# A hybrid attention and convolution step on eight cores: the keys' squares summed by one float32 product, and the steps around the scores listed at other places

## The chip, the cores and the metric

One Trainium2 chip, all eight cores, one launch. A time is in device microseconds of the slowest core. Each core runs the same program on its own rows; no core waits for another.

## The reference, cut to what matters

```python
q, k, v, f_logit, g_a, glu_in, g_b, m_a, m_b = split(h @ w_in)     # h = adaLN(RMSNorm(x))
q = rmsnorm(q.reshape(B, T, 8, 128), q_g)
k = rmsnorm(k.reshape(B, T, 8, 128), k_g)                          # the sum of squares changed here
s = q @ k.T * 128**-0.5 + F_q - F_k                                # F: running sum of log forget gates
y_a = (softmax(masked s) @ v) * silu(g_a)
u = ga_lin * sigmoid(ga_gate)
y_b = silu(layernorm(depthwise_conv31(u))) * silu(g_b)
merged = sigmoid(m_a) * (y_a @ w_oa) + sigmoid(m_b) * (y_b @ w_ob)
x = x + gate * (merged @ w_out)
```

512 frames of a new stream and 64 frames of a running one with 1024 cached rows, width 2048, 8 heads of 128, everything in float32. New keys, values, forget logs and the convolution's last rows are outputs too.

## The kernel before

Seven cores hold 74 frames of the prompt each, the eighth the 64 sample frames. Every core reads all weights: 192 MB in all go through one DMA queue that SP issues, as a stream of 338 pieces of 128 x 1024 float32 (512 KB). A ring `w_raw` of twelve slots takes them: SP issues the load of piece n when piece n-12 is used up (L577). Products are made of two parts. ACT writes the high half of a piece (`w_hi`, type fp32r, L724, a ring of eight), DVE subtracts it from the piece (`w_lo`, L937, in place), and TensorE makes three fp32r passes (high x high, high x low, low x high). A plain float32 product is not split.

The stream is a list (`make_plan`). Positions 0 to 79 are the adaLN weights and the first heads' keys and values. From 80 on there are chunks of the other projections (`chunk`, 6 passes of 512 columns at L1493 to a piece), keys and values of heads 3 to 7 (`kv`, 24 passes at L1474, two pieces to a matrix), and `gate` pieces, which only DVE reads (L950). Positions 94 to 209 follow a pattern of seven: two chunk pieces, gate, two chunk pieces, gate, one `kv` piece. From 210 on there are merge gates `ma`, `mb`, then `pa`, `pb`, `out`.

All other work is laid beside this stream by hand. The same function writes for TensorE, ACT, DVE and SP which step (`stage`) stands at which position. An engine walks its list in order: at position n TensorE multiplies piece n and then does its steps of n; ACT and DVE do their steps of n and then split pieces ahead, up to n+8 (`AHEAD`), DVE also the gate piece n+4; SP does its steps of n after it has issued the load of piece n+12. `begins(us, n)` is the first position that begins at least so long after n ends by the planner's busy times, `follows(us, n)` the first that ends so long after n begins. Semaphores make each step right wherever it stands; the position only sets what it may hold up.

One head t goes through these steps:
- `keep_kv` (ACT, L843) takes the key or value out of PSUM into `kv_raw`, a ring of three heads.
- `k_square` (ACT, L854 and L855) squares the key twice, into float32 `sq` and fp32r `sq_hi`; `k_square_low` (DVE, L1126) subtracts them; `k_sum` (TensorE, L1386 and L1387) sums both over the 128 partitions by a product with ones, in PSUM bank 7; `k_root` (ACT) and `k_norm` (DVE, L1133) scale the key into `kn`; `k_join` (DVE, L1139) adds cached keys; `store_k` and `store_v` (SP) write outputs.
- `scores` (TensorE, L1404 to L1407), `score_max` (DVE, L1143), `exp` (ACT, L870), `turn_probs` (TensorE, L1414), `turned_probs` (ACT, L878 to L880), `values` (TensorE, L1426, bank 7 too), `attend` (DVE, L1167). Scores and turned probabilities share PSUM banks, so the next scores wait for `turned_probs`. `k_sum` waits until `attend` has read the values listed before it (`VALUES_BEFORE_SUM`).
- `past_k` and `past_v` (SP, L597 and L601) load the next head's cached rows, after `scores` and `values`; `k_join` and `v_tok` (DVE, L1152) wait for their landing.

`turn` (TensorE, L1339 to L1359) transposes values (`v`), queries (`q`), the convolution's input (`u`) and its gate (`gb`) in one PSUM bank. Each turn waits until the turn before it has been read: of `v` by `v_tok`, of `q` by `q_cols` (ACT), of `u` by `conv_in` (DVE), of `gb` by `gate_cols` (ACT). The convolution itself runs on GpSimd (L694, L700) from 273 to 365 us and from 386 to 475 us.

Of the kernel before, what the change touches and what calls it, by code (L numbers as in the profile page):

```python
# [25 lines left out]
F32 = mybir.dt.float32  # L26
# [5 lines left out]
P = 128  # L32
# [63 lines left out]
def make_plan():  # L96
# [92 lines left out]
    for name, c in [u[1:3] for u in stream if u[0] == "chunk" and u[3] == 0]:  # L189
        n = where["chunk", name, c, PIECES - 1]  # L190
        if name == "q":
            at("act", n + 1, "q_square", c)
            n = begins(1, n)
            at("dve", n, "q_sums", c)
            n = begins(1, n)
            at("act", n, "q_root", c)
            at("dve", n, "q_norm", c)
            n = follows(10, n)
            pe(n, 0.3, "turn", "q", c)
            at("act", n + 1, "q_cols", c)  # L200
            queries[c] = follows(2.5, n + 1)
        if name == "ga":
            at("act", n + 1, "sigmoid", "ga", c)
            at("dve", begins(2.5, n), "attn_gate", c)
            gated[c] = begins(2.5, n)
        if name == "gg":
            at("act", n + 1, "sigmoid", "gg", c)
            at("dve", n + 1, "glu", c)
            n = follows(8.5, n + 1)
            pe(n, 0.3, "turn", "u", c)  # L210
            at("dve", n + 1, "conv_in", c)
            at("act", n + 2, "conv_tail", c)
            if c:
                at("sp", n + 3, "store_conv", c)
        if name == "gb":
            at("act", n + 1, "sigmoid", "gb", c)
            n = begins(2.5, n)
            at("dve", n, "conv_gate", c)
            n = follows(4, n)
            pe(n, 0.3, "turn", "gb", c)  # L220
            at("act", n + 1, "gate_cols", c)
        if name in ("ma", "mb"):
            at("act", n + 1, "merge_gate", name, c)
# [13 lines left out]
    for t in range(H):  # L237
        n = max(squares, kept.get((t, 0), first))
        at("act", n, "k_square", t)
        at("dve", start, "select", t)  # L240
        n = begins(2.5 if t else 0.6, n - 1)
        at("dve", n, "k_square_low", t)
        n = follows(7 if t else 2.4, n)
        pe(n, 0.5, "k_sum", t)
        at("act", n + 1, "k_root", t)
        n = max(begins(3, n), start)
        at("dve", n, "k_norm", t)
        squares = n + 1
        keep(t + HEADS0, 0, n)
        n = begins(0.5, n)  # L250
        at("dve", n, "k_join", t)
        at("sp", n + 2, "store_k", t)
        at("sp", max(kept.get((t, 1), first), n), "store_v", t)
        b = max(follows(6 if t else 3, n), queries[t // HC], bias, follows(2, d + 1))
        pe(b, 2.3, "scores", t)
        at("sp", b + 1, "past_k", t + 1)
        at("dve", b + 1, "score_max", t)
        e = begins(2, b)
        at("act", e, "exp", t)
        n = max(begins(0, b) if t else first + 12, kept.get((t, 1), first), begins(5, d))  # L260
        for m in chunk_turns:
            if m <= n < follows(4.5, m):
                n = follows(4.5, m)
        pe(n, 0.5, "turn", "v", t)
        at("dve", n + 1, "v_tok", t)
        keep(t + HEADS0, 1, n + 1)
        n = max(follows(6, e), n + 1)
        pe(n, 0.6, "turn_probs", t)
        at("act", n + 1, "turned_probs", t)
        at("dve", n + 1, "probs_inverse", t)  # L270
        d = max(follows(8, n + 1), gated[t // HC])
        pe(d, 2.0, "values", t)
        at("sp", d + 1, "past_v", t + 1)
        at("dve", d + 1, "attend", t)
        start = b + 1

    n = max(follows(3, d + 1), where["chunk", "ma", 0, 0])
    pe(n, 0.5, "turn_attended")
    at("act", n + 1, "attended_high")
    at("dve", begins(1, n), "attended_low")  # L280
    n = where["chunk", "ma", 2, 1]
# [77 lines left out]
def build(nc, a, o):  # L359
    ctx = ExitStack()  # L360
    with ctx:
# [43 lines left out]
        ones = sb("ones", [P, P])  # L405
        ones_r = sb("ones_r", [P, P], F32R)
        ident = sb("ident", [P, P])
# [77 lines left out]
        sq = place("sq", [P, WIN], kn_at + 4 * WIN)  # L485
        sq_lo = place("sq_lo", [P, WIN], kn_at + 4 * WIN, F32R)
        sq_hi = sb("sq_hi", [P, WIN], F32R)
        sq_c = place("sq_c", [P, H, OWN], kn_at)
# [5 lines left out]
        def sem(name):  # L494
# [24 lines left out]
        k_logged, q_logged, x_logged, ln_logged = sem("k_logged"), sem("q_logged"), sem("x_logged"), sem("ln_logged")  # L519
        sq_ready, sq_lo_ready, ss_done, root_ready, k_normed, kn_ready = (  # L520
            sem(n) for n in ("sq_ready", "sq_lo_ready", "ss_done", "root_ready", "k_normed", "kn_ready"))
        kv_kept, sel_ready, past_landed, pastv_landed = sem("kv_kept"), sem("sel_ready"), sem("past_landed"), sem("pastv_landed")
# [135 lines left out]
        def _(pool):  # L658
# [6 lines left out]
            pool.memset(pick[:], 0.0).then_inc(padded, 1)  # L665
            pool.memset(ones_r[:].bitcast(F32), 1.0).then_inc(zeroed, 1)
            pool.memset(g_rows[:].bitcast(F32), 0.0).then_inc(zeroed, 1)
            pool.wait_ge(pool_step, 4)
            pool.wait_ge(padded, 2)
            pool.wait_ge(zeroed, 2)  # L670
            for quarter in range(4):
# [37 lines left out]
        def _(act):  # L709
# [37 lines left out]

            act.wait_ge(zeroed, 2)
            act.wait_ge(gp_done, 1)
# [25 lines left out]
            def stage(what, *arg):  # L775
# [68 lines left out]
                if what == "k_square":  # L844
# [9 lines left out]
                    act.activation(sq[:], kv_raw[:, t % HEADS0, 0], ACT.Square).then_inc(sq_ready, 1)  # L854
                    act.activation(sq_hi[:], kv_raw[:, t % HEADS0, 0], ACT.Square).then_inc(sq_ready, 1)  # L855
                if what == "k_root":
# [67 lines left out]
        def _(dve):  # L924
# [124 lines left out]
            def stage(what, *arg):  # L1049
# [68 lines left out]
                if what == "select":  # L1118
# [3 lines left out]
                    dve.tensor_scalar(sel[:], ones[:, 0:OWN], sel_col[:, t:t + 1], None, ALU.mult).then_inc(sel_ready, 1)  # L1122
                if what == "k_square_low":
                    t, = arg
                    dve.wait_ge(sq_ready, 2 * t + 2)
                    dve.tensor_tensor(sq_lo[:], sq[:], sq_hi[:].bitcast(F32), ALU.subtract).then_inc(sq_lo_ready, 1)  # L1126
                if what == "k_norm":
# [109 lines left out]
        def _(pe):  # L1237
# [127 lines left out]
            def stage(what, *arg):  # L1365
# [10 lines left out]
                if what == "k_sum":  # L1376

                    t, = arg
                    pe.wait_ge(sq_lo_ready, t + 1)
                    if t == 0:  # L1380
                        pe.wait_ge(f_rows_ready, 1)
                    else:
                        pe.wait_ge(k_logged, t)
                    if VALUES_BEFORE_SUM[t]:
                        pe.wait_ge(attended, VALUES_BEFORE_SUM[t])
                    pe.matmul(ps[:, B_SS], ones_r[:], sq_hi[:], start=True, stop=False)  # L1386
                    pe.matmul(ps[:, B_SS], ones_r[:], sq_lo[:], start=False, stop=True).then_inc(ss_done, 1)  # L1387
                if what == "scores":
# [266 lines left out]
```

## Time and profile before

| | us |
|---|---|
| median of 3 runs | 633.09 (632.55 to 633.29) |
| the profiled execution | 636.94 |
| its span on the slowest core (core 6) | 635.2 |
| spans of the eight cores | 628.3 to 635.2 |
| TensorE busy / DVE / ACT / GpSimd, core 6 | 590.5 / 469.9 / 368.0 / 184.2 |
| DMA: 192.53 MB, share of the 16 engines in the one queue | 95.2% |
| the chain that ended last: TensorE / DMA / DVE | 58% / 27% / 5% |

A busy TensorE in this table counts the modelled ends of pipelined matmuls; the spacing of their starts in the order of time tells its real pace. The DMA share tells whether the weight stream rests.

### The profile page before, as it was taken

What the parts mean: (1) busy time and instruction counts of PE and PEld (TensorE: products, weight loads), DVE (VectorE), ACT (ScalarE), POOL (GpSimd) and SP (SyncE); (2) the same over time, 40 slices, a digit from 0 to 9 for tenths busy, and PEclk for the clock granted to TensorE, in tenths of its full rate; (3) what the DMA queues carried; (4) which work ended last, traced back from release to release, by engine and by line L of the source; (5) the groups of instructions that cost most, each with busy time, mean ns of one, the idle gap of its engine ahead of it and who ended that gap; (6) DMA issues with size and microseconds to landing.
All of it is one profiled execution on the core that took longest, in us unless ns stands there. A gap on an engine that the chain in (4) does not pass through costs nothing.

```text
span 635.2 us, 8514 instructions; the slowest of 8 cores (628.3 to 635.2 us)
## 1 busy us (share of the span) xinstructions
PE 590.5 (93%) x3142; PEld 398.2 (63%) x3142; DVE 469.9 (74%) x496; ACT 368.0 (58%) x467; POOL 184.2 (29%) x147
## 2 busy tenths in 40 slices
PE   5359999999999999989999999999999989899986
PEld 4135666667576777757777777776566656556553
DVE  2523333337688867779799986997999978989884
ACT  4423333337657646563754574864966996676762
POOL 2000000000000000089999806999970001100000
PEclk9679999999999999989999999999999989899999
DMA  8999999999999999998999999979999999999993
GB/s 216 316 335 317 328 334 322 329 332 326 322 309 304 227 336 300 308 276 269 281 300 304 322 292 275 333 256 240 327 318 327 338 317 326 309 332 325 338 334 125
DMA packets 56937, 192.53 MB, mean 303 GB/s; under 512 B 9966, under 2 KB 10350, under 8 KB 56383
## 3 DMA queue, kind: packets, MB, share of 16 engines
q1 hardware_dynamic: 56896, 191.99, 95.2%
q8 instruction: 25, 0.41, 0.3%
q14 instruction: 16, 0.13, 0.1%
HBM read 190.62 MB, written 1.34 MB: 302 GB/s over the span
## 4 chain that ended last, share of the span: by engine, by line
PE 58%; DMA 27%; DVE 5%; SPq 4%; ACT 3%; issue 2%; ACTq 0%; DVEq 0%
PE ps L1493 23%; DMA w_raw<-in_w 22%; PE ps L1474 13%; PE ps L1300 5%; DMA past_k<-in_past_k 5%; PE ps L1510 5%; DVE w_lo L937 4%; PE ps L1426 3%; PE ps L1407 2%; PE ps L1524 2%; SPq L628 2%; ACT w_hi L724 2%; PE ps L1271 1%; SPq L577 1%; ACT L715 1%
## 5 line engine op out<-in xcount | busy, mean ns | idle before, releaser
L937 DVE TENSOR_TENSOR w_lo<-w_raw,w_hi 128x1024 fp32r<-128x1024 f32 (+1 forms) x240 | 317.7, 1355 | 73.3 <-ACT w_hi L724 71.8
L724 ACT ACTIVATE w_hi<-w_raw 128x1024 fp32r<-128x1024 f32 (+1 forms) x240 | 245.6, 1048 | 139.3 <-DMA w_raw<-in_w 92.4
L694 POOL TENSOR_TENSOR taps<-ext,conv_w 128x296 f32<-128x296 f32 x62 | 78.4, 1267 | 292.9 <-DVE ext L1108 288.4
L1493 PE MATMUL ps<-w_hi,h_hi 128*74 128x512 f32 (+1 forms) x288 | 117.1, 406 | 3.1 <-DVE w_lo L937 3.0
L1493 PE MATMUL ps<-w_lo,h_hi 128*74 128x512 f32 (+1 forms) x288 | 114.1, 396 | 0.0
L1493 PE MATMUL ps<-w_hi,h_lo 128*74 128x512 f32 (+1 forms) x288 | 113.9, 395 | 0.0
L700 POOL TENSOR_TENSOR acc<-taps,acc 128x296 f32<-128x296 f32 x58 | 94.1, 1623 | 0.0
L1493 PEld LDWEIGHTS ps<-w_hi,h_hi 128*74 128x74 f32 (+1 forms) x288 | 43.3, 150 | 28.5 <-DVE w_lo L937 7.7
L1493 PEld LDWEIGHTS ps<-w_lo,h_hi 128*74 128x74 f32 (+1 forms) x288 | 43.3, 150 | 24.1 <-issue 1.1
L1474 PE MATMUL ps<-h_hi,w_hi 128*128 128x512 f32 x144 | 56.7, 394 | 0.0
L1493 PEld LDWEIGHTS ps<-w_hi,h_lo 128*74 128x74 f32 (+1 forms) x288 | 43.5, 151 | 20.4 <-issue 0.7
L1474 PE MATMUL ps<-h_hi,w_lo 128*128 128x512 f32 x144 | 56.2, 390 | 0.0
L1474 PE MATMUL ps<-h_lo,w_hi 128*128 128x512 f32 x144 | 56.1, 390 | 0.0
L1300 PE MATMUL ps<-h_hi,w_hi 128*128 128x512 f32 x112 | 46.0, 411 | 0.0
L950 DVE SCALAR_TENSOR_TENSOR gate_acc<-w_raw,c_silu,gate_acc 128x1024 f32<-128x1024 f32 x30 | 44.6, 1488 | 0.0
L1271 PE MATMUL ps<-w_raw,c_pad 128*32 128x256 f32 x512 | 36.1, 406 | 8.7 <-DMA w_raw<-in_w 8.6
L1300 PE MATMUL ps<-h_hi,w_lo 128*128 128x512 f32 x112 | 43.9, 392 | 0.0
L1300 PE MATMUL ps<-h_lo,w_hi 128*128 128x512 f32 x112 | 43.8, 391 | 0.0
L979 DVE TENSOR_TENSOR h_lo<-x_t,h_hi 128x512 fp32r<-128x512 f32 x16 | 11.0, 689 | 35.1 <-PE ps L1310 32.7
L762 ACT ACTIVATE x_t<-x_t,shift_s,scale_c 128x448 f32<-128x448 f32 x16 | 12.1, 755 | 39.5 <-DVE scale_c L1001 39.5
L1271 PEld LDWEIGHTS ps<-w_raw,c_pad 128*32 128x32 f32 x512 | 15.1, 116 | 28.8 <-DMA w_raw<-in_w 16.5
L1474 PEld LDWEIGHTS ps<-h_hi,w_hi 128*128 128x128 f32 x144 | 27.1, 188 | 5.8
(196 smaller groups left out, 745.3 us busy)
## 6 DMA issues: line engine op xcount, KB each, us to landing
w_raw<-in_w SPq DMA_DIRECT2D x322, 512.0 KB, 10.2
w_raw<-in_w_kv SPq DMA_DIRECT2D x16, 448.0 KB, 12.3
past_v<-in_past_v SPq DMA_DIRECT2D x8, 576.0 KB, 7.3
x_t<-in_x SPq DMA_DIRECT2D x4, 1024.0 KB, 12.4
past_k<-in_past_k SPq DMA_DIRECT2D x8, 512.0 KB, 10.2
x_own<-in_x_own SPq DMA_DIRECT2D x4, 128.0 KB
out_y<-y_out SPq DMA_DIRECT2D x4, 128.0 KB
ext<-in_state SPq DMA_DIRECT2D x1, 416.0 KB, 10.9
```

Source lines behind the costliest of these rows:

```text
L628: sp.dma_start(dst[:], a[name]).then_inc(const_in, 16)
L694: pool.tensor_tensor(taps[:, w % 2], ext[:, four, w:w + OWN], conv_w[:, four, w:w + 1].broadcast_to([P, HC, OWN]), ALU.mult).then_inc(conv ...
L700: pool.tensor_tensor(acc[:] if w < W else cv[:, four], taps[:, (w - 1) % 2], acc[:] if w > 1 else conv_w[:, four, W:W + 1].broadcast_to([P ...
L724: act.activation(w_hi[:, s % PARTS, 0:w], w_raw[:, n % RING, 0:w], ACT.Copy).then_inc(hi_ready, 1)
L937: dve.tensor_tensor(w_lo[:, n % RING, 0:w], w_raw[:, n % RING, 0:w], w_hi[:, s % PARTS, 0:w].bitcast(F32), ALU.subtract).then_inc(lo_ready, 1)
L950: ins = dve.scalar_tensor_tensor(out=dst, in0=w_raw[:, n % RING], scalar=c_silu[:, k:k + 1], in1=dst, op0=ALU.mult, op1=ALU.add)
L1271: mm = pe.matmul(ps[TC * j:TC * (j + 1), B_SS, 0:2 * P], c_pad[:, CK * q + kk], w_raw[:, n % RING, 2 * P * j:2 * P * (j + 1)], start=(q == ...
L1300: mm = pe.matmul(ps[:, j], w[:, P * j:P * (j + 1)], x[:, k], start=(k == 0 and m == 0), stop=(k == KT - 1 and m == 2))
L1426: mm = pe.matmul(ps[0:OWN, B_AV, 0:P], p_t[0:n, j], v_tok[:, j] if j < ST else past_v[0:n, j - ST], start=(j == 0), stop=(j == KEY_T - 1))
L1474: mm = pe.matmul(ps[:, B_KV], w[:, P * kk:P * (kk + 1)], x[:, k], start=(k == 0 and m == 0), stop=(k == KT - 1 and m == 2))
L1493: mm = pe.matmul(ps[0:WIN - first, chunk_bank(name, c)], x[:, k, first:WIN], w[:, CW * kk:CW * (kk + 1)], start=(k == 0 and m == 0), stop= ...
L1510: mm = pe.matmul(ps[0:OWN, 2 * (j % 2) + b], x[:, k], w[:, CW * kk:CW * (kk + 1)], start=(k == 0 and m == 0), stop=(k == H - 1 and m == 2))
```

## The change

The square of the keys is written once, in float32, and summed by one plain float32 product with `ones`; `sq_hi`, `sq_lo`, `ones_r`, the subtraction and its semaphore go. The planner changes the places of steps. The positions that come out, with the same stream (TensorE unless named; before, then after):

| step | before | after |
|---|---|---|
| scores of heads 0 to 7 | 101 117 131 145 159 173 187 215 | 105 120 133 148 162 176 189 214 |
| score_max (DVE) | 102 118 132 146 160 174 188 216 | 107 122 135 150 164 178 191 216 |
| turn_probs | 108 123 137 151 165 179 193 222 | 115 129 143 157 171 185 199 222 |
| values | 115 129 143 157 171 185 199 229 | 122 136 150 164 178 192 204 229 |
| attend (DVE) | 116 130 144 158 172 186 200 230 | 123 137 151 165 179 193 205 230 |
| turn of v | 92 120 136 148 162 176 192 216 | 92 128 142 156 170 184 198 215 |
| v_tok (DVE) | 93 121 137 149 163 177 193 217 | 93 129 143 157 171 185 199 216 |
| k_square (ACT) | 81 88 103 119 133 147 173 201 | 81 90 109 124 137 152 173 201 |
| k_sum | 83 94 109 124 137 152 178 205 | 83 94 115 129 143 157 178 204 |
| k_norm (DVE) | 87 102 118 132 146 160 181 209 | 87 106 121 134 149 163 183 208 |
| k_join (DVE) | 89 104 120 134 148 162 183 211 | 89 113 128 141 156 170 185 210 |
| past_k of heads 1 to 7 (SP) | 102 118 132 146 160 174 188 | 106 121 134 149 163 177 190 |
| past_v of heads 1 to 7 (SP) | 116 130 144 158 172 186 200 | 123 137 151 165 179 193 205 |
| store_k (SP) | 91 106 122 136 150 164 185 213 | 91 115 130 143 158 172 187 212 |
| q_root (ACT), q_norm (DVE), turn of q, chunk 0 | 92 92 96 | 95 97 102 |
| the same, chunk 1 | 146 146 152 | 149 151 157 |
| conv_tail (ACT) of 2 chunks / store_conv (SP) | 135 191 / 192 | 138 194 / 192 |
| attended_high (ACT), attended_low (DVE) | 233 234 | 235 236 |

At 157 TensorE's steps stand in the order turn of q, turn_probs 3, k_sum 5; at 178 and 204 values stand before k_sum. The other turns (`u` at 133 and 189, `gb` at 203 and 213), glu, gates and the sigmoids keep their places.

```diff
@@ make_plan, queries
             n = begins(1, n)
             at("dve", n, "q_sums", c)
+            n = begins(3, n)
+            at("act", n, "q_root", c)
             n = begins(1, n)
-            at("act", n, "q_root", c)
             at("dve", n, "q_norm", c)
-            n = follows(10, n)
+            n = follows(8, n)
             pe(n, 0.3, "turn", "q", c)
@@ convolution
-            at("act", n + 2, "conv_tail", c)
+            at("act", n + 5, "conv_tail", c)
@@ heads
         n = begins(2.5 if t else 0.6, n - 1)
-        at("dve", n, "k_square_low", t)
         n = follows(7 if t else 2.4, n)
-        pe(n, 0.5, "k_sum", t)
+        pe(n, 0.9, "k_sum", t)
         at("act", n + 1, "k_root", t)
         n = max(begins(3, n), start)
         at("dve", n, "k_norm", t)
-        squares = n + 1
+        squares = n + 3
         keep(t + HEADS0, 0, n)
-        n = begins(0.5, n)
+        n = max(begins(0.5, n), start + 7 if t else 0)
         at("dve", n, "k_join", t)
         at("sp", n + 2, "store_k", t)
         at("sp", max(kept.get((t, 1), first), n), "store_v", t)
-        b = max(follows(6 if t else 3, n), queries[t // HC], bias, follows(2, d + 1))
+        b = max(follows(6 if t else 3, n), queries[t // HC], bias, follows(4, p + 1) if t else 0)
         pe(b, 2.3, "scores", t)
         at("sp", b + 1, "past_k", t + 1)
-        at("dve", b + 1, "score_max", t)
-        e = begins(2, b)
+        at("dve", b + 2, "score_max", t)
+        e = begins(3, b)
         at("act", e, "exp", t)
@@
         pe(n, 0.6, "turn_probs", t)
+        p = n
@@ after the heads
-    at("act", n + 1, "attended_high")
-    at("dve", begins(1, n), "attended_low")
+    at("act", n + 3, "attended_high")
+    at("dve", begins(1, n + 2), "attended_low")
@@ ScalarE, k_square
                     act.activation(sq[:], kv_raw[:, t % HEADS0, 0], ACT.Square).then_inc(sq_ready, 1)
-                    act.activation(sq_hi[:], kv_raw[:, t % HEADS0, 0], ACT.Square).then_inc(sq_ready, 1)
@@ VectorE
-                if what == "k_square_low":
-                    t, = arg
-                    dve.wait_ge(sq_ready, 2 * t + 2)
-                    dve.tensor_tensor(sq_lo[:], sq[:], sq_hi[:].bitcast(F32), ALU.subtract).then_inc(sq_lo_ready, 1)
@@ TensorE, k_sum
-                    pe.wait_ge(sq_lo_ready, t + 1)
+                    pe.wait_ge(sq_ready, t + 1)
...
-                    pe.matmul(ps[:, B_SS], ones_r[:], sq_hi[:], start=True, stop=False)
-                    pe.matmul(ps[:, B_SS], ones_r[:], sq_lo[:], start=False, stop=True).then_inc(ss_done, 1)
+                    pe.matmul(ps[:, B_SS], ones[:], sq[:], start=True, stop=True).then_inc(ss_done, 1)
```

On GpSimd the memset of `ones_r` goes, and two waits count one memset less.

## Rows read from the trace of the kernel before

**Rows 1.** the cores: span and granted clock

```profile
core 6: 635.2 us, clock 0.979
core 7: 628.3 us, clock 0.984
```

**Rows 2.** three stretches; columns: busy us of each engine (instructions), PEclk, DMA share, GB/s

```profile
290.00:300.00 10.00, 10.00 (x52) 6.26 (x51) 9.82 (x12) 2.21 (x4) 9.77 (x7) 1.00 0.70 235
...
410.00:430.00 20.00, 20.00 (x92) 14.85 (x91) 18.26 (x13) 12.86 (x15) 19.45 (x15) 1.00 0.70 250
430.00:620.00 190.00, 181.70 (x800) 110.56 (x799) 169.29 (x150) 139.42 (x158) 47.20 (x32) 0.98 1.00 321
```

**Rows 3.** waits of TensorE, 150 to 430 us: total, times, longest

```profile
PE ps L1386 <- DVE sq_lo L1126: 3.9, 3, 2.4
```

**Rows 4.** the same on core 0

```profile
PE ps L1386 <- DVE sq_lo L1126: 2.8, 2, 1.6
```

**Rows 5.** order of time on TensorE, 277 us: start, length, instruction, idle before

```profile
277.28 0.50 PE L1386 MATMUL ps<-sq_hi,ones_r 128*128 128x512 f32 x1 [2.36 <-DVE sq_lo L1126]
...
277.90 0.63 PE L1493 MATMUL ps<-w_hi,h_hi 128*74 128x512 f32 x1
```

**Rows 6.** groups by form: busy us, mean ns of one, idle before

```profile
L700 POOL TENSOR_TENSOR acc<-taps,acc 128x296 f32<-128x296 f32 x58 | 94.1, 1623 | 0.0
...
L1126 DVE TENSOR_TENSOR sq_lo<-sq,sq_hi 128x512 fp32r<-128x512 f32 x8 | 6.6, 825 | 0.1
...
L1152 DVE TENSOR_TENSOR v_tok<-ps,past_v 128x512 f32<-128x512 f32 x8 | 5.4, 680 | 0.2 <-DVE nat L1083 0.2
...
L1167 DVE SCALAR_TENSOR_TENSOR y_a<-ps,stat_inv,y_a 74x128 f32<-74x128 f32 x8 | 2.7, 338 | 0.2 <-DVEq L1117 0.2
```

**Rows 7.** order of time on ACT, 163 us

```profile
163.73 0.64 ACT L854 ACTIVATE sq<-kv_raw 128x512 f32<-128x512 f32 x1
```

**Rows 8.** waits of all engines: total, times, longest

```profile
DVE kn L1139 <- DMA past_k<-in_past_k: 11.9, 4, 3.7
```

**Rows 9.** order of time on TensorE, 362 us

```profile
362.26 0.40 PE L1386 MATMUL ps<-sq_hi,ones_r 128*128 128x512 f32 x1
...
362.72 0.39 PE L1493 MATMUL ps<-w_hi,h_hi 128*104 128x512 f32 x1
```

**Rows 10.** the chain that ended last, in order of time: start, length, work

```profile
310.12 2.77 PE ps L1493 x12
312.89 5.45 PE ps L1474 x24
318.33 2.11 PE ps L1426 x18
...
552.63 0.86 PE ps L1445 x2
```

**Rows 11.** order of time on TensorE, 308 us

```profile
308.29 0.40 PE L1493 MATMUL ps<-w_lo,h_hi 128*74 128x512 f32 x1
```

**Rows 12.** order of time on ACT, 317 us

```profile
317.25 1.06 ACT L724 ACTIVATE w_hi<-w_raw 128x1024 fp32r<-128x1024 f32 x1 [1.58 <-DMA w_raw<-in_w]
```

**Rows 13.** order of time on DVE, 317 to 325 us

```profile
317.69 5.25 DVE L937 TENSOR_TENSOR w_lo<-w_raw,w_hi 128x1024 fp32r<-128x1024 f32 x3
322.86 1.71 DVE L950 SCALAR_TENSOR_TENSOR gate_acc<-w_raw,c_silu,gate_acc 128x1024 f32<-128x1024 f32 x1
```

**Rows 14.** what TensorE waited for ahead of L1358: us, times

```profile
  DVE v_tok L1152: 0.5, 1
```

**Rows 15.** order of time on TensorE, 353 and 356 us

```profile
353.51 0.46 PE L1493 MATMUL ps<-w_hi,h_hi 128*104 128x512 f32 x1
...
356.35 0.60 PE L1353 MATMUL ps<-ident,kv_raw 128*128 128x128 f32 x4
```

**Rows 16.** order of time on ACT, 363 us

```profile
362.96 1.06 ACT L724 ACTIVATE w_hi<-w_raw 128x1024 fp32r<-128x1024 f32 x1 [2.19 <-DMA w_raw<-in_w]
```

**Rows 17.** order of time on DVE, 365 us

```profile
365.04 1.21 DVE L937 TENSOR_TENSOR w_lo<-w_raw,w_hi 128x1024 fp32r<-128x1024 f32 x1
```

More of the change, by code:

```diff
@@ L405, in build @@
         ones = sb("ones", [P, P])
-        ones_r = sb("ones_r", [P, P], F32R)
         ident = sb("ident", [P, P])
@@ L485, in build @@
         sq = place("sq", [P, WIN], kn_at + 4 * WIN)
-        sq_lo = place("sq_lo", [P, WIN], kn_at + 4 * WIN, F32R)
-        sq_hi = sb("sq_hi", [P, WIN], F32R)
         sq_c = place("sq_c", [P, H, OWN], kn_at)
@@ L519, in build @@
         k_logged, q_logged, x_logged, ln_logged = sem("k_logged"), sem("q_logged"), sem("x_logged"), sem("ln_logged")
-        sq_ready, sq_lo_ready, ss_done, root_ready, k_normed, kn_ready = (
-            sem(n) for n in ("sq_ready", "sq_lo_ready", "ss_done", "root_ready", "k_normed", "kn_ready"))
+        sq_ready, ss_done, root_ready, k_normed, kn_ready = (
+            sem(n) for n in ("sq_ready", "ss_done", "root_ready", "k_normed", "kn_ready"))
         kv_kept, sel_ready, past_landed, pastv_landed = sem("kv_kept"), sem("sel_ready"), sem("past_landed"), sem("pastv_landed")
@@ L665, in _ @@
             pool.memset(pick[:], 0.0).then_inc(padded, 1)
-            pool.memset(ones_r[:].bitcast(F32), 1.0).then_inc(zeroed, 1)
             pool.memset(g_rows[:].bitcast(F32), 0.0).then_inc(zeroed, 1)
@@ L669, in _ @@
             pool.wait_ge(padded, 2)
-            pool.wait_ge(zeroed, 2)
+            pool.wait_ge(zeroed, 1)
             for quarter in range(4):
@@ L746, in _ @@
             act.activation(wf[:, :, 0:H], wf_in[:], ACT.Copy).then_inc(wf_ready, 1)
-            act.wait_ge(zeroed, 2)
+            act.wait_ge(zeroed, 1)
             act.wait_ge(gp_done, 1)
```

## The prediction

> **What bounds the kernel now.** I read the cores first, then the busy time and the DMA share by stretch, then what TensorE waited for, and last the orders of time around the steps that move. The cores end up to seven microseconds apart [rows 1]. The stretches show two regimes [rows 2]. From 430 to 620 us the DMA share is 1.00: the weight stream never rests, and the end is set by the time at which it leaves 430. Before that it rests, most around 295 (share 0.70) and from 410 to 430 (0.70), because a load may be issued only when the piece twelve places earlier is used up. So TensorE paces the kernel until its last K/V piece (position 209, near 427), and a microsecond that it gains or loses before that point moves the end by a microsecond. Of waits, TensorE has one kind there: L1386, the sum of the keys' squares, waits for the low half of the squares, 3.9 us in three waits on the slowest core [rows 3], 2.8 us on core 0 [rows 4]. The longest, 2.36 us, is followed by eight matmuls of 0.63 us each [rows 5] where the like take 0.39 at the full clock [rows 9]; they start 0.2 us further apart, the clock having fallen to its lower level for them: 8 x 0.2 = 1.6 us more. All else up to 430 is matmuls back to back.
>
> **The low half goes.** Eight subtractions of 0.83 us leave DVE [rows 6] and eight squarings leave ACT; none is on the path by itself, they free their engines. With them goes TensorE's wait: the square of head 0 is written from 163.7 us on [rows 7], and TensorE asks for it near 168.7, so it will not wait. The others waited behind a DVE that stood at the join of the former head for past_k (11.9 us in four waits [rows 8]); the join now comes seven places after the load may be issued, not two, and the square waits only for ACT. I take the full -3.9 and the clock's -1.6: **-5.5 us** on the profiled core. A core without the clock loss gets -2 to -3.
>
> **The product itself.** Two fp32r passes go, one plain fp32 product comes. From the start of L1386 to the next matmul is 0.46 us (362.26 to 362.72), and 0.57 us where it had waited; I take 0.50 [rows 9]. A plain fp32 product of 512 columns is L1445: 0.86 us for its two instructions [rows 10]. 8 x (0.87 - 0.50) = **+3.0 us** (2.4 to 3.3), on TensorE, with nothing over it. The Trainium skill, page "FP8 and Floating Point Precision", section "TensorE Precision Notes", says true fp32 is four passes through the array; at 0.23 us a pass (12 passes in 2.77 us [rows 10]) that is 0.92 us, and the term would be 3.4. It speaks against this change, and the row bears it out.
>
> **The moved steps.** Each engine walks one list in order. DVE and ACT at position n first do the steps listed at n, then split piece up to n+8, and the load of that piece was issued when TensorE was through with n-4. So a step at n on DVE cannot run before that piece's landing, which near the end of the K/V pieces is later than TensorE is at n. I went through each wait of TensorE on a step of DVE or ACT in the new order; worked out from the planner's rules, most keep 1 to 5 us of room. Three don't.
>
> (a) *Turn of q, second chunk.* It moves from 152 to 157, and the turn of v of head 3 from 148 to 156. A turn waits until the one before is read: q at 157 waits for v_tok of head 3, which is now a DVE step at 157, behind the split of piece 164 and the gate of 160. Count from the end of piece 152 (308.5 [rows 11]), when load 164 is issued. TensorE: pieces 154 and 155 2.77 and a K/V piece 5.45 [rows 10], the turn of v 0.4 (356.35 to the next matmul at 356.71 [rows 15]): at the turn of q 8.7 us later. DVE: ACT's split of 164 begins at 317.25 (8.7 after) and ends at 9.8 [rows 12]; then w_lo 1.7, gate 1.7 [rows 13], v_tok 0.7 [rows 6]: 13.9. TensorE stands **5.2 us** (13.9 less 8.7). Bounds: in the trace DVE itself came to this point at 324.5, behind a queue that began with the past_k wait, which makes 16.7 and a stall of 8.0; a landing 3 us earlier with DVE at the 1.2 us of a quiet w_lo [rows 17] makes 1.3. The same wait exists already, 0.5 us once [rows 14]. So long a stall should also drop the clock, as 2.36 us did: +1.6 (0 to 2). **+6.8 us.** The Trainium skill, page "SBUF — State Buffer", section "SBUF: two separate sides", calls the port that DVE shares with GpSimd an exclusive lock, the loser blocking for the whole instruction; a w_lo and a gate could then each lose up to 1.6 us, the GpSimd add [rows 6], and the stall would be up to 2.3 us longer. The row of w_lo during the convolution shows 1.7 us against the quiet 1.2, half a microsecond and not 1.6, so I keep the row.
>
> (b) *k_sum 6 behind values 4.* Both now stand at 178, sum behind values. They share a PSUM bank, so the sum waits until DVE has read the values (`attend` 4, at 179, behind the split of 186). Scores 5, which the new order puts three places later, end at 353.5 [rows 15]; with them counted either way TensorE then needs two pieces 2.77, K/V 5.45 and values 2.11 [rows 10] and is at the sum at 363.8. ACT's split of 186 begins at 362.96 [rows 16], DVE's ends at 366.2 [rows 17], plus 0.34 [rows 6]: 2.7 us late; DVE has one subtraction less in front, so I take **+2.5 us**. Bounds 0.6, the drain and `attend` alone, to 2.9.
>
> (c) *k_sum 7 behind values 6*, both at 204. DVE is less behind there, the split of 211 is done before the values: drain plus 0.34 plus two signals, **+0.6 us** (0.5 to 1.5).
>
> (d) *The rest.* Scores come 3 places later (2 or 4 in some heads), values 7, v turns 6 to 8; exp, score_max, select and k_norm follow. turn u at 133 behind v_tok 1 at 129, scores 2 at 133 behind turned_probs 1 at 130, and scores 6 at 189 behind the join at 185 have under 1 us of room: **+0.5 us** (0 to 3). SP: past_k and past_v loads follow their scores and values, so they are issued as late as these and nothing waits longer on them; store_k of heads 2 and 4 is issued only four or five places ahead of the k_norm that waits for its end, so DVE may stand 1 to 4 us there, under TensorE's lead of 6 us or more of split pieces; if that lead is gone, it costs as much. store_conv waits at SP place 192 for conv_tail, now at ACT place 194: some 5 us in which loads 205 to 207 queue behind it. TensorE reaches them about 10 us after, so I cost it at nothing; if that cover is gone, 1 to 2 us. Later attended_high, attended_low and the memset that goes lie beside a full DMA stream: 0.
>
> **Sum.** -5.5 + 3.0 + 6.8 + 2.5 + 0.6 + 0.5 = +7.9 us against the profiled execution's own 636.94 (span 635.2 and 1.7 around it): 644.8. The median of the runs, 633.09, lies 3.9 lower, so its slowest core cannot have carried the 5.5; I give it 2.5, near core 0's waits without the clock. +13.4 - 2.5 = +10.9: **644 us**, 1.7% slower. What is late next: the K/V stretch as before, then the stream from 430 on, moved as a whole.
>
> **Rivals.**
> 1. *The turn of q is not held* (v_tok lands in time because the DVE is freed of 6.6 us and the past_k waits): 644 - 6.8 = 637; with the other two at their low ends 635. For it: DVE had lost 3 us to past_k just ahead. Against: the landing alone (8.7 us) is as long as TensorE's whole way. 0.13.
> 2. *Faster.* The waits for the low half are the only TensorE waits in the stage; if all of them go with the clock loss in ordinary runs too, and (a) to (d) find cover, then -5.5 + 3.0 = 630.6. It decides at the point where v_tok and both `attend` are done before TensorE arrives, and where more than 3.0 us of waits stood on the slowest core. 0.05.
> 3. *Nothing to be seen*: waits removed equal the product's 3.0, stalls small: 633. 0.05.
> 4. *DVE falls behind.* New waits on k_stored come when the convolution on GpSimd stretches w_lo to 1.7; split pieces run out and TensorE waits again, 3 to 5 us over the forecast: 648. Against: it loses 6.6 us of work. 0.12.
> The rest, 0.65, is the forecast.
>
> **Numbers.** About 0.2% is what a measurement of this kernel can tell. Forecast 644; it and rivals 1 and 4 with the bounds give 636 to 650. Faster 0.05, same 0.05, slower 0.90.
>
> **What would show it.** Right: L1386's successor waits for nothing at heads 0 to 5; L1358's second q group waits some 5 us for v_tok near 315 to 320, with a lower clock after it; two waits on L1167 at the sums of heads 6 and 7; the DMA share falls below 0.8 around them and is still 1.00 after the last K/V piece; DVE no longer waits for past_k. Wrong: TensorE back to back through 157, or a weight stream that rests after 430, so that a TensorE microsecond is not an end microsecond.

## The result, and the profile after

643.3 us median against 632.8 us of the kernel before in the same runs: 1.0168 times as long (95% interval 1.0137 to 1.0200), 10.5 us more. The forecast was 644.0, with 636 to 650 as its range. The profiled execution took 644.2 us, 7.3 more than the profiled one of before (636.94). In some executions the cores of one die show a lower granted clock and take longer, whatever the kernel; the ratios here and below leave these out.

The cores of the changed kernel first, to be held against [rows 1]:

```profile
core 1: 642.4 us, clock 0.967
core 2: 642.5 us, clock 0.972
...
core 6: 631.8 us, clock 0.983
core 7: 639.1 us, clock 0.976
```

The fastest and the slowest core stand 11 us apart, where it had been 7. The stretches of core 2, which answer to [rows 2]; columns: busy us of each engine (instructions), PEclk, DMA share, GB/s:

```profile
310.00:330.00 20.00, 15.17 (x61) 10.01 (x61) 15.09 (x13) 9.39 (x13) 19.45 (x16) 0.83 0.57 184
410.00:430.00 20.00, 19.47 (x98) 13.66 (x97) 12.04 (x11) 12.81 (x18) 19.30 (x18) 1.00 0.70 238
430.00:620.00 190.00, 182.21 (x804) 112.10 (x803) 168.93 (x152) 139.10 (x159) 49.51 (x34) 0.98 0.97 320
```

From 310 to 330 TensorE is busy for only 15 of 20 us, at a mean granted clock of 0.83, and the DMA share falls to 0.57. Behind 430 the share is 0.97, where it had been 1.00. What TensorE waited for from 150 to 440 us on core 2, which answers to [rows 3]; columns: us in all, times, longest:

```profile
PE ps L1350 <- DVE v_tok L1144: 4.8, 1, 4.8
PE ps L1378 <- DVE y_a L1159: 2.5, 2, 1.9
PE ps L1395 <- issue: 1.2, 1, 1.2
```

The wait for the low half is gone. In its place stand one wait of the turn of q for `v_tok`, two of the sums for `attend` (y_a), and one at the first scores with no releaser shown. Over the eight cores the first is 2.7 to 4.8 us (mean 4.0), the sums' two together 1.1 to 4.1 (mean 2.2), the last 0.2 to 1.2 on three cores. The longest one in TensorE's order of time, core 2:

```profile
311.87 0.39 PE L1465 MATMUL ps<-h_hi,w_lo 128*128 128x512 f32 x1
317.08 0.75 PE L1350 MATMUL ps<-ident,nat 74*128 74x74 f32 x4 [4.83 <-DVE v_tok L1144]
317.63 1.32 PE L1405 MATMUL ps<-ident,probs 74*128 74x74 f32 x9
318.74 1.15 PE L1378 MATMUL ps<-sq,ones 128*128 128x512 f32 x1
```

and DVE in the same microseconds:

```profile
311.81 1.24 DVE L1131 TENSOR_TENSOR kn<-kn,past_k 128x448 f32<-128x448 f32 x1
312.98 1.70 DVE L933 TENSOR_TENSOR w_lo<-w_raw,w_hi 128x1024 fp32r<-128x1024 f32 x1
314.61 1.82 DVE L946 SCALAR_TENSOR_TENSOR gate_acc<-w_raw,c_silu,gate_acc 128x1024 f32<-128x1024 f32 x1
316.35 0.68 DVE L1144 TENSOR_TENSOR v_tok<-ps,past_v 128x512 f32<-128x512 f32 x1
```

TensorE had turned v of head 3 some six microseconds earlier; DVE reads it only behind the join of head 4 (L1131), the split of piece 164 and the gate of 160. Two things make that split late. ACT can write its half only when the piece has landed:

```profile
311.58 1.06 ACT L721 ACTIVATE w_hi<-w_raw 128x1024 fp32r<-128x1024 f32 x1 [1.71 <-DMA w_raw<-in_w]
```

and DVE is busy itself: on this core its queue has no gap from 295 us on but one of 0.24, and it comes to the split 0.3 us after ACT is done. On cores 1 and 6 DVE stands 0.9 and 0.8 us for ACT's half, so there the load holds it. After the wait the granted clock is lower, core 2:

```profile
319.00:324.00 5.00, 5.00 (x12) 2.88 (x12) 0.46 (x1) 4.94 (x9) 4.76 (x7) 0.56 0.00 0
```

The sum of head 6 waits in a similar way:

```profile
364.37 1.19 PE L1417 MATMUL ps<-past_v,p_t 128*74 128x128 f32 x8
367.48 1.72 PE L1378 MATMUL ps<-sq,ones 128*128 128x512 f32 x2 [1.92 <-DVE y_a L1159]
368.21 1.42 PE L1484 MATMUL ps<-w_hi,h_hi 128*104 128x512 f32 x1
369.42 0.63 PE L1484 MATMUL ps<-w_hi,h_lo 128*104 128x512 f32 x1
```

DVE has five instructions in front of its `attend`, the last row here; the first of them is the split that waited 1.82 us for ACT:

```profile
362.13 1.23 DVE L933 TENSOR_TENSOR w_lo<-w_raw,w_hi 128x1024 fp32r<-128x1024 f32 x1 [1.82 <-ACT w_hi L721]
363.27 1.28 DVE L946 SCALAR_TENSOR_TENSOR gate_acc<-w_raw,c_silu,gate_acc 128x1024 f32<-128x1024 f32 x1
364.47 1.28 DVE L1135 TENSOR_REDUCE stat_max<-ps 74x1 f32<-74x1088 f32 x1
365.79 0.15 DVE L1136 TENSOR_SCALAR stat_neg<-stat_max 74x1 f32<-74x1 f32 x1
365.86 1.21 DVE L933 TENSOR_TENSOR w_lo<-w_raw,w_hi 128x1024 fp32r<-128x1024 f32 x1
366.99 0.34 DVE L1159 SCALAR_TENSOR_TENSOR y_a<-ps,stat_inv,y_a 74x128 f32<-74x128 f32 x1
```

The plain product at the full clock, head 4 on core 2 (before: [rows 9]):

```profile
284.00 1.07 PE L1378 MATMUL ps<-sq,ones 128*128 128x512 f32 x2
284.51 0.80 PE L1484 MATMUL ps<-w_hi,h_hi 128*74 128x512 f32 x1
285.14 0.39 PE L1484 MATMUL ps<-w_hi,h_lo 128*74 128x512 f32 x1
```

From its start to the second matmul of the piece behind it are 1.14 us; one matmul of that piece takes 0.23, so 0.91 us belong to the product. Its duration alone would say less: the first matmul of the next piece is held too, its next one starting 0.63 us after it and not 0.23.

DVE's waits over 150 to 430 us on core 2: none for past_k (11.9 us in [rows 8]), none for a store of k. In SyncE's queue the store of the convolution's tail waits, 1.4 us where some 5 had been foreseen:

```profile
SPq L610 <- ACT tail L808: 1.4, 1, 1.4
```

To see where the time went by size, I took the stretch from TensorE's first matmul of K/V piece 108 to its first one of K/V piece 209, on all eight cores, from the starts of its matmuls. Means over the cores, in us; "product" is what the sums of the six heads in it take up on TensorE with what they hold back of the next piece, "lower level" what matmuls of the pieces lose where they start 0.43 us apart and not 0.23, "steps" everything between the pieces but the product, with the waits named above and their like:

| kernel | stretch | product | steps | lower level | slowest core reaches 209 at |
|---|---|---|---|---|---|
| before | 208.4 | 3.1 | 38.4 | 0.5 | 421.9 |
| changed | 218.8 | 6.9 | 44.6 | 1.4 | 432.7 |
| e1_vtok | 216.0 | 6.4 | 42.6 | 1.0 | 432.7 |
| e2_sums | 216.2 | 6.5 | 43.0 | 0.8 | 431.6 |
| e3_both | 209.0 | 5.5 | 37.7 | 0.0 | 427.6 |
| e6_cols | 209.2 | 5.5 | 37.9 | 0.0 | 419.4 |
| e11_plain | 208.9 | 5.3 | 37.3 | 0.0 | 418.4 |
| e9_twice | 214.1 | 10.4 | 37.3 | 0.0 | 425.3 |
| e8_join | 206.7 | 2.9 | 37.3 | 0.0 | 417.4 |
| e10_head0 | 206.7 | 2.9 | 37.3 | 0.0 | 415.3 |

What each row has beside these, 165.8 to 166.5, are the pieces at the full clock. Changed less before is 10.4: product 3.8, steps 6.2, lower level 0.9, less 0.5 for the pieces. Counted in the same way over all eight heads, the products take 4.2 us before, 7.3 in e3, where every one runs at the full clock, 8.7 in the changed kernel, 7.1 in e11 and 13.9 in e9.

### The profile page after: what moved, and what is told of

It is laid out like the page before. It is cut to its first block, busy times and chain, and to the rows that moved or that the text cites. A ratio compares the mean times of both kernels' runs of the same rounds, so it can differ in the third digit from the quotient of the medians.

```text
span 642.5 us, 8497 instructions; the slowest of 8 cores (631.8 to 642.5 us)
## 1 busy us (share of the span) xinstructions
PE 596.0 (93%) x3142; PEld 400.4 (62%) x3142; DVE 456.5 (71%) x488; ACT 363.3 (57%) x459; POOL 172.4 (27%) x146
## 4 chain that ended last, share of the span: by engine, by line
PE 59%; DMA 22%; DVE 8%; SPq 4%; issue 4%; ACT 3%; DVEq 0%; ACTq 0%
PE ps L1484 23%; DMA w_raw<-in_w 22%; PE ps L1465 12%; PE ps L1292 5%; PE ps L1515 5%; DVE w_lo L933 5%; PE ps L1501 4%; PE ps L1417 2%; SPq L626 2%; PE ps L1398 2%; SPq L575 2%; ACT w_hi L721 2%; PE ps L1378 1%; DVE gate_acc L946 1%; PE ps L1263 1%
## 5 line engine op out<-in xcount | busy, mean ns | idle before, releaser
L933 DVE TENSOR_TENSOR w_lo<-w_raw,w_hi 128x1024 fp32r<-128x1024 f32 (+1 forms) x240 | 309.0, 1320 | 100.5 <-ACT w_hi L721 99.7
L691 POOL TENSOR_TENSOR taps<-ext,conv_w 128x296 f32<-128x296 f32 x62 | 71.2, 1149 | 307.1 <-DVE ext L1104 302.6
L1484 PE MATMUL ps<-w_hi,h_hi 128*74 128x512 f32 (+1 forms) x288 | 119.8, 416 | 2.7 <-DVE w_lo L933 2.5
L697 POOL TENSOR_TENSOR acc<-taps,acc 128x296 f32<-128x296 f32 x58 | 89.8, 1548 | 0.0
L1465 PEld LDWEIGHTS ps<-h_hi,w_lo 128*128 128x128 f32 x144 | 27.0, 188 | 5.8
## 6 DMA issues: line engine op xcount, KB each, us to landing
x_t<-in_x SPq DMA_DIRECT2D x4, 1024.0 KB, 11.9
```

Source lines behind the costliest of these rows:

```text
L691: pool.tensor_tensor(taps[:, w % 2], ext[:, four, w:w + OWN], conv_w[:, four, w:w + 1].broadcast_to([P, HC, OWN]), ALU.mult).then_inc(conv ...
L697: pool.tensor_tensor(acc[:] if w < W else cv[:, four], taps[:, (w - 1) % 2], acc[:] if w > 1 else conv_w[:, four, W:W + 1].broadcast_to([P ...
L933: dve.tensor_tensor(w_lo[:, n % RING, 0:w], w_raw[:, n % RING, 0:w], w_hi[:, s % PARTS, 0:w].bitcast(F32), ALU.subtract).then_inc(lo_ready, 1)
L1465: mm = pe.matmul(ps[:, B_KV], w[:, P * kk:P * (kk + 1)], x[:, k], start=(k == 0 and m == 0), stop=(k == KT - 1 and m == 2))
L1484: mm = pe.matmul(ps[0:WIN - first, chunk_bank(name, c)], x[:, k, first:WIN], w[:, CW * kk:CW * (kk + 1)], start=(k == 0 and m == 0), stop= ...
```

## The experiments

Times of different sets of runs come from chips whose kernel before takes 631.6 to 640.2 us, so each run is judged by its ratio to the kernel before in its own set.

**The step that holds the turn of q (e1).**

```diff
-        at("dve", n + 1, "v_tok", t)
+        at("dve", n if t == 3 else n + 1, "v_tok", t)
```

> The changed kernel with one step of DVE moved up one place: v_tok of head 3 at 156, ahead of the join of head 4 and of the splits and gates that DVE does between 156 and 157. Theory (the wait of the turn of q for v_tok is a whole microsecond at the end for each microsecond waited): the wait of 2.7 to 4.8 us at the second q group falls below 1 us on all cores, the matmuls behind it run at the full clock, and the time is 643.3 less 4.1 and less about 1 of clock: 638 (637 to 639.5). Rival A (the loads pace the stretch, and the wait only moves to the next piece that needs one): TensorE waits for w_lo in place of v_tok, the time stays above 641.5. Rival B (TensorE turns v only when DVE is there already, so DVE now stands and its later splits are late): waits on w_lo near 330, 641 to 645.

Measured: 1.0125 (1.0090 to 1.0160). The wait for `v_tok` was gone on five cores and 0.8 to 1.4 us on three. But the sums' waits for `attend` rose to 3.2 to 5.5 us (mean 4.5, from 2.2). The slowest core, core 3:

```profile
PE ps L1378 <- DVE y_a L1159: 5.5, 2, 5.0
PE ps L1395 <- issue: 2.1, 1, 2.1
```

So the first stall's place and cause are shown; part of its price was handed on. Counted from the start of K/V piece 108, on average over the cores, TensorE begins its last matmul of values 4 at position 178 6.2 us earlier than in the changed kernel (148.2 us against 154.4), but DVE's `attend` of them ends only 3.9 us earlier (152.3 against 156.2): in front of it stand DVE's splits and a gate, and on core 3 ACT waited 2.2 and 0.9 us for the loads of two of these pieces. Neither the theory's 638 (1.008) nor a rival of this run was right; it is what the run on both moves had as its rival C.

**The sums put ahead of the values (e2).**

```diff
-        pe(n, 0.9, "k_sum", t)
-        at("act", n + 1, "k_root", t)
+        m = n - {6: 2, 7: 1}.get(t, 0)
+        pe(m, 0.9, "k_sum", t)
+        at("act", m + 1, "k_root", t)
```

> The changed kernel with the sums of heads 6 and 7 (and ACT's roots) put two and one places earlier, ahead of the values of heads 4 and 6 and not behind them. Theory: the waits for attend (0.5 to 3.6 us at head 6, 0.5 at head 7) and the drain before them go, and with them the lower clock on the slowest cores; values now wait for k_root, which ACT has done in time. 643.3 less 3: 640.3 (639 to 641.5). Rival A (the loads pace this stretch too): the time stays within 1 us of 643.3. Rival B (values wait for the root in place of the sum for attend): a new wait of 0.5 to 2 us on ACT before the values, 642 to 643.5.

Measured: 1.0131 (1.0091 to 1.0171), near the theory's 640.3 (1.012). No wait for `attend` is left; the one for `v_tok` stays, 3.2 to 6.5 us. Core 7:

```profile
PE ps L1351 <- DVE v_tok L1145: 6.5, 1, 6.5
PE ps L1396 <- issue: 0.5, 1, 0.5
```

**Both moves (e3).**

> Both moves at once. Theory: the two stalls are in series on TensorE and add up: 643.3 less 5.1 less 3 is 635 (633.5 to 637), still above the 632.8 of the kernel before, by the plain float32 product less the waits for the low half. Rival A (loads pace): above 641. Rival C (once TensorE isn't held at 157 it comes earlier to 178 and waits there longer): the two savings overlap, 637 to 639.

Measured: 1.0024 (1.0003 to 1.0044), the theory's 635 (1.0035) within its interval. In the table the stretch falls to 209.0, the lower level to nothing: the two stalls and the clock behind them are the loss beside the product. That the savings simply add up, as the theory had it, doesn't hold by e1; the total does. What was left was on one core, 4 us above all others:

```profile
core 3: 641.6 us, clock 0.975
...
core 5: 637.6 us, clock 0.977
core 6: 637.6 us, clock 0.980
```

It is the wait without a releaser, 4.8 us at the first scores. ACT and TensorE of core 3 there:

```profile
209.04 1.06 ACT L722 ACTIVATE w_hi<-w_raw 128x1024 fp32r<-128x1024 f32 x1 [2.30 <-DMA w_raw<-in_w]
210.01 0.58 ACT L841 ACTIVATE kv_raw<-ps 128x512 f32<-128x512 f32 x1
...
210.48 1.05 ACT L722 ACTIVATE w_hi<-w_raw 128x1024 fp32r<-128x1024 f32 x1
...
211.43 0.50 ACT L803 ACTIVATE qn<-ps,q_gs 128x296 f32<-128x296 f32 x1
...
212.33 1.16 PE L1396 MATMUL ps<-g_rows,sel 128*74 128x512 f32 x3 [4.75 <-issue]
```

The scores begin when the query columns (qn) are written, and these stand behind two splits, one of which waited 2.30 us for its load. The change had put the first turn of q from 96 to 102 and the first scores only from 101 to 105.

**The first chunk's query columns (e6), on top of both moves.**

```diff
-            at("act", n + 1, "q_cols", c)
+            at("act", n + 1 if c else n, "q_cols", c)
```

> Both moves, and the query columns of the first chunk (q_cols 0 on ACT) written at 102 and not at 103, ahead of keep_kv and of the split of piece 110. In the run with both moves the first scores waited 0.2 to 4.8 us with no releaser shown; ACT wrote the columns 0.4 us before they began on the core that waited 4.8. Theory: ACT's place behind two splits is the cause; the wait falls under 0.5 us on all cores, and since that core was the slowest, the ratio goes from 1.0024 to 0.998 (0.996 to 1.000). Rival (the bias row or a load holds these scores, not the columns): the wait stays, ratio 1.002.

Measured: 1.0024 (1.0008 to 1.0041). The wait is gone from all eight cores, so its cause is shown; the ratio did not move, against the 0.998 expected. In its profile all cores reach 209 by 419.4 us, near the 418.4 of the kernel with the product alone (below). Why the ratio stayed is open: the two sets ran on chips 8 us apart, and e3's one profile need not show how often a core waits 4.8 us. It is not the slowest core alone: the mean of the eight spans, over all runs of a set that the ratio uses, stands 1.3 us above that of the kernel before in e3 and in e6.

**The product alone (e4, and the same kernel again as e11).** The kernel before, its plan untouched but for the low half's step, which goes:

```diff
-                    act.activation(sq_hi[:], kv_raw[:, t % HEADS0, 0], ACT.Square).then_inc(sq_ready, 1)
...
-                    pe.wait_ge(sq_lo_ready, t + 1)
+                    pe.wait_ge(sq_ready, t + 1)
...
-                    pe.matmul(ps[:, B_SS], ones_r[:], sq_hi[:], start=True, stop=False)
-                    pe.matmul(ps[:, B_SS], ones_r[:], sq_lo[:], start=False, stop=True).then_inc(ss_done, 1)
+                    pe.matmul(ps[:, B_SS], ones[:], sq[:], start=True, stop=True).then_inc(ss_done, 1)
```

> The kernel before with the product alone changed: one plain float32 product, no high and low half, all else in its old place. Theory: its price is what TensorE's starts show at the full clock, 0.91 us a product against 0.47 for the pair, 8 times 0.44 or 3.5 us, less the 1.5 to 2.5 us that TensorE waited for the low half: 632.8 plus 1 to 2 is 634 (632.5 to 635.5). Rival D (the product is the cost, the placement is not): near 643. Rival E (the low half's waits were the dearer part): 631 or less.

> The kernel before with the plain product alone, the same kernel as in the first set, now as the yardstick for the doubled one. Theory: 8 times 0.44 us more for the products, 1 to 2.5 us less of waits for the low half: 0.999 to 1.002 of the kernel before, as it was (0.9992).

Measured: 0.9992 (0.9974 to 1.0009) and 1.0014 (1.0001 to 1.0028). The product, 2.8 us more by the traces (7.06 less 4.23), and the waits that it spares nearly cancel. Rival D falls: the loss is in the placement.

**The product twice (e9), in that kernel.**

```diff
+                    pe.matmul(ps[:, B_SS], ones[:], sq[:], start=True, stop=True)
                     pe.matmul(ps[:, B_SS], ones[:], sq[:], start=True, stop=True).then_inc(ss_done, 1)
```

> That kernel with the plain product issued twice for each head, the second one writing the same sums over the first. It takes the price of the product by itself and how much of a TensorE microsecond ahead of the last K/V piece comes out at the end. Theory: 8 times 0.91 is 7.3 us on TensorE and 6.3 to 7.3 us at the end, 1.011 (1.009 to 1.012) of the kernel before when the single one is at 0.999. By the first forecast's duration of 0.87 it would be 7.0. Rival (other work of TensorE, or a wait that comes after it, swallows part of it): under 4 us, below 1.006.

Measured: 1.0138 (1.0118 to 1.0157), against the single one's 1.0014: 0.0124 of 631.6 us, or 7.8 us (some 6.3 to 9.3 by the two intervals), for 6.9 us of work on TensorE (13.92 less 7.06; 0.86 a product and not the 0.91 that I had taken). So a microsecond of TensorE ahead of the last K/V piece is a microsecond of the whole, about. The ratio lies above the range's 1.012; the step from the single one, 0.0124, is the 0.012 of the theory, which had set the single one at 0.999.

**The join alone (e8), and with the plain product for head 0 (e10).** The first is one line in the kernel before; the second keeps it and lets head 0 take the plain product, so that DVE makes low halves for heads 1 to 7 only.

```diff
-        n = begins(0.5, n)
+        n = max(begins(0.5, n), start + 7 if t else 0)
         at("dve", n, "k_join", t)
```

> The kernel before with the join of the keys alone put at least seven places after the scores, as in the changed kernel, and nothing else. It takes past_k's landing out of DVE's way. Theory: the waits of TensorE for the low half (0.6 to 3.9 us by core) came from DVE standing at the join; they fall under 0.5 us, 0.997 of the kernel before (0.995 to 0.999). Rival G (DVE is late by its own work): the waits stay, 1.000.

Measured: 0.9990 (0.9970 to 1.0010), which fits the theory's range and the rival's 1.000; the profile decides for the theory, but for head 0. Before, the waits of 0.6 to 3.9 us by core (mean 2.1) were 1.2 at head 0, on every core, and 0.9 at heads 3 to 5, on five cores. The latter are gone. Head 0's stays, 0.5 to 2.2 us on seven cores, so not all waits fell under 0.5 us; that head's DVE step has no join in front of it. Here on core 2:

```profile
168.18 0.39 PE L1493 MATMUL ps<-w_lo,h_hi 128*74 128x512 f32 x1
170.81 0.50 PE L1386 MATMUL ps<-sq_hi,ones_r 128*128 128x512 f32 x1 [2.24 <-DVE sq_lo L1126]
```

> The kernel before with the join moved, as in the run on the join, and the plain product for head 0 only, whose sum was the only one that still waited for its low half (0.5 to 2.2 us on seven cores). Theory: that wait goes for 0.44 us of product; TensorE then waits for nothing of the heads, and the time is 0.8 us under the kernel with the join alone: 0.9975 of the kernel before (0.996 to 0.9995). Rival (the end is set by the loads of the slowest core, not by TensorE, once no wait is left): 0.999 to 1.000, as with the join alone.

Measured: 0.9975 (0.9962 to 0.9989), 630.3 us against 631.6: faster than the kernel before and than the product alone (1.0014 in the same set). Against the join alone (0.9990) the intervals overlap. TensorE waits for no step of the heads on any core, 0.6 us for the split of one piece on four of them.

**The pair with everything else of the change (e7).** The kernel of e6 with the two fp32r passes and DVE's low half back:

```diff
+        at("dve", n - {6: 2, 7: 1}.get(t, 0), "k_square_low", t)
...
-                    pe.matmul(ps[:, B_SS], ones[:], sq[:], start=True, stop=True).then_inc(ss_done, 1)
+                    pe.matmul(ps[:, B_SS], ones_r[:], sq_hi[:], start=True, stop=False)
+                    pe.matmul(ps[:, B_SS], ones_r[:], sq_lo[:], start=False, stop=True).then_inc(ss_done, 1)
```

> The former with the pair of fp32r products and DVE's low half back (low half of head 6 two places and of head 7 one place earlier, like their sums). Theory: what is left of the change's loss is the product; the pair takes 0.47 us against 0.91, so 8 times 0.44 or 3.5 us less, 0.993 of the kernel before (0.991 to 0.996), since the join stands later and no longer holds the low half. Rival F (the low half waits again behind splits and gates on DVE): 1 to 3 us of waits at the sums, 0.996 to 0.999.

Measured: 1.0122 (1.0080 to 1.0163). Rival F, and dearer than it said: 3.5 to 9.3 us of waits, on core 6:

```profile
PE ps L1389 <- DVE sq_lo L1129: 9.3, 3, 4.4
```

They stand at heads 0, 6 and 7. Heads 6 and 7 are those whose sums I had moved up, so the run doesn't tell what the pair costs where the change had its sums; it shows that a step on DVE two places (head 6) or one place (head 7) in front of TensorE's use of it is too late in this stretch.

**The changed kernel once more (e12).** A first set of its runs (e5) gives no ratio; its times were 658 to 663 us.

> The changed kernel itself once more, as the yardstick of the single moves (its last runs were disturbed). Theory: 1.017 (1.014 to 1.020) of the kernel before, so that the two moves gave 2.7, 2.3 and together 9.2 us since the stalls overlap. Else below 1.013: the single moves gave nothing and only the two together do.

Measured: 1.0213 (1.0190 to 1.0236), more than the 1.0168 at first and above the range's 1.020; waits for `v_tok` of 3.3 to 5.8 us and for `attend` of 1.1 to 4.1, as in the first profile. Taken from either, the single moves gave 0.4 to 0.9 per cent each and both together 1.4 to 1.9. On the later ratio they would all but add up, so the ratios don't tell whether the stalls overlap. The stretch of the table does, for it hardly differs between the sets (208.9 and 209.1 us for the product alone in two sets, 218.8 and 218.9 for the changed kernel): e1 takes 2.8 us off it, e2 2.6, and both together 9.8. The two stalls aren't alike in this: e1 lets the later wait grow by 2.3 us, while e2 leaves the earlier one as it was (4.3 us on average, from 4.0).

## Why the prediction came out as it did

**TensorE paces the kernel up to 427 us: right in the main.** e9 shows it, 7.8 us at the end for 6.9 us of work. In the changed kernel the mean delay over the cores was 8.4 us at the start of the last K/V piece and 6.9 at the end, so 1.5 us of it was made good. That fits the DMA share behind 430, 0.97 and not the 1.00 of the forecast.

**The low half goes: right.** Its wait is nowhere. That DVE stood at the join for past_k is shown by e8, where moving the join alone leaves only head 0's wait, more than half of the mean. On ordinary runs I gave it 2.5 us; with 2.8 us of product against it, e4 and e11 (-0.5 and +0.9 us) put it at 1.9 to 3.3.

**The product: right at the full clock, without its share of the lower one.** The term was +3.0 (2.4 to 3.3), out of 0.87 and 0.50 us a head. At the full clock all eight measured 7.3 us in e3 and 7.1 in e11 against 4.2 before, +3.1 and +2.8: 0.85 to 0.97 us each, by its place, for the plain product and mostly 0.46 to 0.57 for the pair. The 0.91 and 0.47 [rows 9] of my expectations are one place of each, and their 3.5 us was too much. What I had not seen is that 0.4 of the 0.9 us stand behind the product, in the matmul that follows. The four passes of the Trainium skill ("FP8 and Floating Point Precision", "TensorE Precision Notes"), which I had set at 0.92 us beside the sum, agree with the 0.91 of the trace. Where the clock is at its lower level a product takes twice that, 2.0 us, and one or two of the eight fell wholly or in part into such stretches on every core: 8.7 us in all, +4.5 and not +3.0. I had no term for that.

**(a) The turn of q: right.** Forecast 5.2 us, measured 2.7 to 4.8, 4.8 on the profiled core. There piece 152 ends near 303.5; TensorE is at the turn at 312.1, 8.6 us later (8.7 forecast), and v_tok ends at 317.0, 13.5 later (13.9). The split took 1.70, the gate 1.82. What I had left out is the join of head 4; with it DVE's queue held the split on core 2 for 0.3 us longer than the load did. The lock of the Trainium skill's "SBUF — State Buffer", "SBUF: two separate sides", would have made this stall up to 7.5, by my estimate; the rows of w_lo and gate keep to the half microsecond more that the row of before showed. But the stall's worth alone was less than the 6.8 forecast: undoing it (e1) gave 2.7 us by the first ratio and 2.8 in the stretch, as the next stall grew. The clock behind the stalls, 1.6 us in the forecast, took about 2.8 on average: 1.4 on the pieces (the table) and 1.4 on the products (8.7 less 7.3).

**(b) and (c) The sums behind the values: right in kind, (b) wider than its bounds.** Forecast 2.5 (0.6 to 2.9) and 0.6; measured 0.5 to 3.6 at head 6 (mean 1.7) and 0.5 at head 7. What I had not counted is that the search for the maximum of head 5 (1.43 us on DVE) now stands at 178, in front of `attend`; by these rows the 3.6 would be about 2.2 without it (an estimate, 3.6 less 1.43), within my bound of 2.9. The clock behind this stall, which I priced at nothing, fell on the cores with the long ones: 0.63 us matmuls on core 2.

**(d) The rest: the size was right, the place was missed.** I named the turn of u, scores 2 and scores 6. None waited. The wait came at the first scores, for the first chunk's query columns, 0.2 to 1.2 us on three cores and up to 4.8 in e3. No wait of DVE on a store of k was seen, and the store of the convolution's tail cost nothing that shows.

**The rivals.** None came. Rival 1 (turn of q not held) needed a DVE freed of its queue. DVE no longer waited for past_k, but on core 2 its queue had hardly a gap ahead of this place; and the load alone would still have made it late: ACT ended its half of piece 164 at 312.6 us, when TensorE already stood, with split, gate and `v_tok` to come. The sum of +10.9 against the measured +10.5 is closer than its parts, and that is luck in part: the product's lower-level share (1.4 us) and the maximum in front of `attend` were missing, and the wait of (a) was too large for the mean core (4.0, not 5.2).

**Why 10 us and not 7.** The profiled execution of before was a long one, 4.1 us above the median of its runs; the one of the changed kernel was 0.9 above. 7.3 + 4.1 - 0.9 is the 10.5; the forecast had allowed 3.9 for it. So what grew is best seen in the runs of one set, that of e12: the mean of the eight cores' spans went from 627.4 to 637.8 us, 10.4 more, and the slowest core stood 5.4 us above that mean, not 2.6. The stalls differ by core, and the time follows the slowest. That the spread is made of stalls and clock is read from the first profile and holds only roughly: core 6, 631.8 us, has the shortest wait for `v_tok`, 2.7 us; cores 1, 2 and 4, 642 us, have 3.8 to 4.8 there and 2.5 to 4.1 for `attend`; but core 7, with 4.6 and 2.7, took 639.1.

## What to carry to other kernels

When steps are moved in hand-ordered queues, list for each engine what stands between the producer's new place and the step that the consumer waits for, loads included: two steps at one place are not in time for each other if a third queue hands over between them. Of two stalls in series that both hang on loads, undoing the earlier one can lengthen the later (here 3.6 us of the one wait went and 2.3 came back in the other); price them together. A split product that is cheap on the bound engine loses its gain when its helper is late: here 2.8 us less on TensorE against 2.1 us of waits and the clock behind them. Moving the step that made the helper late, and taking the plain product for the one head whose low half was still late, beat the kernel before by 0.25 per cent and the product alone by 0.4.

## What the runs showed of the hardware

The plain float32 product of 512 columns holds TensorE for 0.85 to 0.97 us at the full clock, by its place (0.91 in the rows above, of which 0.4 appear behind it, as a late second matmul of the next piece). Behind the wait of 4.8 us the granted clock was 0.56 from 319 to 324 us, where it had been at the 2.4 GHz level and now stood for the most part at the 1.2 GHz level, and the same product took 2.0 us; behind the waits of 0.5 us the matmuls kept the full clock.
